# Streaming the expert weights in 1 MB pieces instead of 2 MB pieces, in a decoder layer with 32 experts

## The chip, the cores and the metric

The kernel runs on one core of a Trainium2 chip. The metric is the device time of one execution in microseconds (us). Before the change the median of three runs is 1193.68 us (1193.01 to 1194.25).

## The reference

One decoder layer over 256 tokens of width 1024, in float32: two kinds of attention side by side, a cross-attention into 256 memory tokens, and a mixture of 32 experts, with a layer norm after each. The change touches only the experts:

```python
def moe_ffn(h, w_router, b_router, w_mlp1, b_mlp1, w_mlp2, b_mlp2):
    logits = (xt @ w_router + b_router)
    top_val, top_idx = lax.top_k(logits, TOP_K)          # 4 of 32
    top_w = jax.nn.softmax(top_val, axis=-1)
    ...
    for e in range(N_EXPERTS):
        hid = clamped_swiglu(xt @ w_mlp1[e] + b_mlp1[e])  # 1024 x 2048
        y = y + combine[:, e:e + 1] * (hid @ w_mlp2[e] + b_mlp2[e])   # 1024 x 1024
```

An expert's weights are 8.39 MB (`w_mlp1`, "up") and 4.19 MB (`w_mlp2`, "down"): 12.58 MB for each of 32 experts, 402.7 MB in all, each byte used once.

## The kernel before

The kernel is written engine by engine, with semaphores between the engines. The first 270 us are attention and routing. Then every engine runs a loop over the experts.

**The ring.** The weights land in `ring`, 20 places of 8 KB on each of 128 partitions (20 x 1.05 MB). Before, a piece fills two places (2.10 MB): 4 up pieces and 2 down pieces make an expert, and the ring has 10 slots. Partition p of an up piece holds the rows 2p and 2p+1 of a block of 256 rows, which lie side by side in memory (16 KB); a down piece holds four neighbouring rows of 4 KB in a partition (16 KB).

**The order of the loads.** SyncE (SP) issues all of them from one queue. It waits, for each piece, until the slot is free, and then issues; what stands behind a waiting issue waits too. In the attention part the ring's memory is still used for other tiles, and `free_place` says what each place waits for. Some pieces are issued between the `w_raw` loads of the attention's weights (`EARLY`); the rest follow them in the order of `PLACE`. The last place, 19, holds `h` and is free only when the first expert's tokens are gathered.

From then on a piece goes to a slot when TensorE (PE) has used what was in it. For the experts written out one by one (`PEELED` of them, and the loads of one expert more) the whole ring is used: load n waits for the use of piece n - `NSLOT`. From there a hardware loop (`sp.Fori(PEELED + 1, E)`) takes over, and it uses only the last `PIECES` slots, from `STEADY` on: there the load of piece k of expert e waits until piece k of expert e - 1 is used (`wait_piece_used`). The other slots stay unused from then on. Before, the loop begins with the loads of expert 10 (experts are counted from 0).

**One expert on PE** (`serve`): bias rows into two banks (L825); 32 up matmuls of 64 token slots (L839; each is two instructions, 64 in all, and `g` = 0, 1 fill the two halves of the array's columns side by side); then `exchange`: two transposes of the weights with which the previous result goes back to the tokens (L807) and `scatter` (L795), which adds the previous expert's result to four accumulators; then `gather`, 48 small matmuls that pick the next expert's tokens (L786); four transposes of the hidden activations (L852), a bias (L857) and 16 down matmuls (L864, 32 instructions). Meanwhile DVE computes the clamped SwiGLU (L1469 to L1480) and copies `back` (L1484), the operand of the next scatter; ACT takes the sigmoid (L1127), copies the gathered tokens (L1115), the turned activations (L1131) and the result `y_e` (L1133).

`scatter` before works on half the rows: the two column halves of the result lie in the partition halves of `y_e`, so for g = 0 and g = 1 it contracts over 64 partitions each, and the two use different row halves of the array.

After the last expert come a last scatter, a layer norm on DVE and POOL (L1177 to L1191) and the output.

Of the kernel before, what the change touches and what calls it, by code (L numbers as in the profile page):

```python
# [28 lines left out]
ds = bass.ds  # L29

P = 128
D = 1024
S = 256
NT = S // P
KC = D // P
# [10 lines left out]
SLOTS = 64  # L46
# [8 lines left out]

PIECES = 6
UP_PIECES = 4
NSLOT = 10  # L60
PEELED = 9
STEADY = PIECES * PEELED % NSLOT
LAG = PEELED - PIECES * PEELED // NSLOT - 1
assert STEADY + PIECES == NSLOT


PLACE = [12, 10, 8, 14, 16, 6, 4, 2, 0, 18]

EARLY = {35: 1, 58: 1}


UNITS = 4
# [73 lines left out]
def decoder_layer(nc, a):  # L146
# [4 lines left out]
    with ExitStack() as ctx:  # L151
        def sb(name, shape, dt=F32):
            return ctx.enter_context(nc.sbuf_tensor(name, shape, dt))
# [3 lines left out]

        banks = [ctx.enter_context(nc.psum_tensor(f"bank{i}", [P, 512], F32)) for i in range(8)]

        ring = sb("ring", [P, 2 * NSLOT, 2048])  # L160
        ring_at = nc.sbuf_base - (2 * NSLOT) * 8192

        def at_place(name, shape, dt, place):

# [38 lines left out]
        aT = shared.rearrange("p (j n) -> p j n", j=GROUP)  # L203
        x_e = shared[:, 0:512].rearrange("p (c n) -> p c n", c=KC)
        y_e = shared[:, 512:1024]
        back = shared[:, 1024:1024 + S].rearrange("p (t n) -> p t n", t=NT)

        bias_parts = sb("bias_parts", [96, 3 * D], BF16)
        pick_w = sb("pick_w", [P, NT, P])
# [111 lines left out]

        def expert_src(e, k):

            if k < UP_PIECES:
                r = 2 * P * k
                return a["w_mlp1"][0, ds(e, 1), r:r + 2 * P, :].rearrange("a (p c) n -> p (a c n)", c=2)
            r = 4 * P * (k - UP_PIECES)
            return a["w_mlp2"][0, ds(e, 1), r:r + 4 * P, :].rearrange("a (p c) n -> p (a c n)", c=4)

        def slot(k):  # L330
            return ring[:, PLACE[k]:PLACE[k] + 2, :].rearrange("p a n -> p (a n)")

        def take_part(eng, part, t):

# [8 lines left out]
        def _(sp):  # L343
# [41 lines left out]
                    sp.wait_ge(gathered, 1)  # L385

            def load(e, k, at):
                sp.dma_start(slot(at), expert_src(e, k)).then_inc(piece_in[at], 16)

            def wait_piece_used(before, k):  # L390


                if k == UP_PIECES - 1:
                    sp.wait_ge(up_done, before + 1)
                elif k == PIECES - 1:
                    sp.wait_ge(down_done, before + 1)
                else:
                    sp.wait_ge(pieces_used, before * (PIECES - 2) + (k + 1 if k < UP_PIECES else k))

            def prefetch(slots):  # L400

                for at in slots:
                    free_place(PLACE[at])
                    free_place(PLACE[at] + 1)
                    load(at // PIECES, at % PIECES, at)

            ahead = 0
# [103 lines left out]
        def _(pe):  # L511
# [268 lines left out]
            def gather():  # L780

                for c in range(KC):
                    for n in range(6):
                        t, part = n // 3, n % 3
                        at = 2 * P * (c // 2) + c % 2
                        mm = pe.matmul(xg[:, SLOTS * c:SLOTS * (c + 1)], h_parts[:, t, part, at:at + 2 * P - 1:2],  # L786
                                       pick[:, t, :], start=(n == 0), stop=(n == 5))
                mm.then_inc(gathered, 1)

            def scatter(last):  # L790

                for t in range(NT):
                    for g in range(2):
                        rows = slice(64 * g, 64 * g + SLOTS)
                        mm = pe.matmul(acc[t][g][:, :], back[rows, t, :], y_e[rows, :], start=False, stop=last)  # L795
                        if last:
                            mm.then_inc(all_added, 1)
                if not last:
                    mm.then_inc(scattered, 1)
# [16 lines left out]
            def serve(now, nxt, piece, first=False, gather_early=False):  # L816

                pe.wait_ge(hot_ready, now)  # L820
                pe.wait_ge(up_read, now)
                for n in range(2):
                    for g in range(2):
                        col = 1024 * g + 512 * n
                        pe.matmul(up[n][64 * g:64 * g + SLOTS, :], hot[:, :], bias_parts[:, col:col + 512],  # L825
                                  start=True, stop=False)
                if first:
                    for t in range(NT):
                        pe.wait_ge(part_ready[t], 3)
                    pe.wait_ge(pick_ready, 1)  # L830
                    gather()
                pe.wait_ge(x_e_ready, now)
                for k in range(KC):
                    if k % 2 == 0:
                        at = piece(k // 2)
                    for n in range(2):
                        for g in range(2):
                            col = 2048 * (k % 2) + 1024 * g + 512 * n
                            mm = pe.matmul(up[n][64 * g:64 * g + SLOTS, :], x_e[:, k, :],  # L839
                                           slot(at)[:, col:col + 512], start=False, stop=(k == KC - 1))  # L840
                    if k % 2:
                        mm.then_inc(pieces_used if k < KC - 1 else up_done, 1)
                    if k == 0 and gather_early:
                        gather_next(nxt)
                exchange(now)
                if not gather_early:
                    gather_next(nxt)

                pe.wait_ge(hid_ready, now)
                pe.wait_ge(back_ready, nxt)  # L850
                for q in range(4):
                    mm = pe.transpose(ty[:, P * q:P * (q + 1)], glu[:, q:512:4], ident)  # L852
                mm.then_inc(hid_turned, 1)

                pe.wait_ge(hidT_ready, now)
                for g in range(2):
                    mm = pe.matmul(ty[64 * g:64 * g + SLOTS, :], hot[:, :],  # L857
                                   bias_parts[:, 2 * FF + 512 * g:2 * FF + 512 * (g + 1)], start=True, stop=False)
                mm.then_inc(hot_used, 1)
                for u in range(2):  # L860
                    at = piece(UP_PIECES + u)
                    for c in range(4):
                        for g in range(2):
                            mm = pe.matmul(ty[64 * g:64 * g + SLOTS, :],  # L864
                                           hidT[:, P * c + 64 * u:P * c + 64 * u + SLOTS],
                                           slot(at)[:, D * c + 512 * g:D * c + 512 * (g + 1)],
                                           start=False, stop=(u == 1 and c == 3))
                    mm.then_inc(pieces_used if u == 0 else down_done, 1)

            def early_piece(e):  # L870

# [265 lines left out]
        def _(dve):  # L1137
# [321 lines left out]
            with dve.Fori(0, sweeps) as s:  # L1459
                with dve.Fori(0, E) as e:  # L1460
                    now = dve.snap(s * E + e + 1)
                    nxt = dve.snap(now + 1)
                    dve.wait_ge(gathered, now)
                    choose(e + 1)

                    dve.wait_ge(up_done, now)
                    for n in range(2):
                        hid = banks[n][:, :].rearrange("p (j c) -> p j c", c=2)
                        last = dve.tensor_scalar(glu[:, S * n:S * (n + 1)], hid[:, :, 0], LIMIT, None, ALU.min)  # L1469
                    last.then_inc(glu_ready, 1)  # L1470
                    for n in range(2):
                        hid = banks[n][:, :].rearrange("p (j c) -> p j c", c=2)
                        last = dve.tensor_scalar(lin[:, S * n:S * (n + 1)], hid[:, :, 1], LIMIT, -LIMIT, ALU.min, ALU.max)
                    last.then_inc(up_read, 1)
                    dve.wait_ge(up_read, nxt)
                    dve.scalar_tensor_tensor(out=lin, in0=lin, scalar=1.0, in1=glu, op0=ALU.add, op1=ALU.mult)\
                        .then_inc(act_ready, 1)
                    dve.wait_ge(act_ready, now)
                    dve.wait_ge(sig_ready, now)
                    dve.tensor_tensor(glu, lin, sig, ALU.mult).then_inc(hid_ready, 1)  # L1480

                    dve.wait_ge(turned, now)
                    dve.wait_ge(scattered, now)
                    dve.tensor_copy(back[:, :, :], banks[2][:, 0:S].rearrange("p (t n) -> p t n", t=NT))\  # L1484
                        .then_inc(back_ready, 1)
                    choose_weighted(e + 1)
                    dve.wait_ge(hot_used, now)
                    mark(e + 1)

                dve.wait_ge(pick_w_ready, s * E + E + 1)  # L1490
                dve.tensor_scalar(pos[:, :, :], pos[:, :, :], -float(SLOTS), None, ALU.add).then_inc(pos_moved, 1)
                dve.wait_ge(pos_moved, s + 1)
# [32 lines left out]
```

## Time and profile before

| | us |
|---|---|
| median of 3 runs | 1193.68 |
| the profiled execution, its own time | 1193.01 |
| its span (first to last instruction) | 1191.2 |
| PE busy | 1085.8 (91% of the span) |
| DVE busy | 326.1 (27%) |
| ACT busy | 261.4 (22%) |

The 40 slices of the page are 29.8 us each. From the eleventh slice to the last but one the DMA engines are 9 tenths or more busy and move 426 to 430 GB/s; in the attention part they move 137 to 290 GB/s. PE is 8 to 9 tenths busy nearly everywhere, at a granted clock of 9 tenths or more. "Busy" for PE counts overlapping instructions once; the mean of one instruction is longer than the distance between two, as they are pipelined. A row of the chain names the work that ended last and released the next.

### The profile page before, as it was taken

The page shows a single profiled execution, that of the slowest core. Times are in us where ns is not written, and L with a number is a line of the kernel's source. Part 1 is how long each engine was busy: PE and PEld are TensorE (multiplying, and loading weights), DVE is VectorE, ACT ScalarE, POOL GpSimd, SP SyncE. Part 2 cuts the span into 40 slices and gives each one's busy share as a digit, 9 for nine tenths or more (in the row PEclk, how much of TensorE's full clock was granted, in tenths as well). Part 3 has the DMA queues.
Part 4 walks back from the last instruction along what each step waited for, and adds up shares of the span by engine and source line. Part 5 has one row for each costly group of instructions (what it writes and reads, how often), then busy time and mean ns, then how long its engine had stood idle before and what let it go on. Part 6 is the DMA issues. An engine that isn't in the chain of part 4 may idle for free.

```text
span 1191.2 us, 16168 instructions
## 1 busy us (share of the span) xinstructions
PE 1085.8 (91%) x6675; PEld 524.6 (44%) x6675; DVE 326.1 (27%) x709; ACT 261.4 (22%) x420; POOL 27.2 (2%) x39
## 2 busy tenths in 40 slices
PE   7899999989999999999988888888888888888895
PEld 5788899853333333333333333333333333333331
DVE  4785686562111121111111111111111111111114
ACT  3565656431111111111111111111111111111110
POOL 4000010020000000000000000000000000000000
PEclk9999999989999999999999999999999999999998
DMA  9844557679999999999999999999999999999994
GB/s 290 273 147 137 200 168 262 250 283 367 427 430 427 426 428 427 427 427 429 429 428 427 430 427 429 429 428 429 428 428 430 427 429 429 427 429 429 427 428 182
DMA packets 48499, 446.01 MB, mean 374 GB/s; under 512 B 4640, under 2 KB 4768, under 8 KB 23792
## 3 DMA queue, kind: packets, MB, share of 16 engines
q1 hardware_dynamic: 46784, 439.80, 89.3%
q0 software_dynamic: 1680, 5.70, 1.7%
q8 instruction: 27, 0.44, 0.1%
q14 instruction: 8, 0.07, 0.0%
HBM read 444.43 MB, written 1.05 MB: 374 GB/s over the span
## 4 chain that ended last, share of the span: by engine, by line
DMA 47%; PE 45%; DVE 3%; ACT 3%; issue 1%; POOL 0%; SPq 0%; DVEq 0%; ACTq 0%
DMA ring<-in_w_mlp 45%; PE bank L839 19%; PE bank L864 6%; PE bank L530 4%; PE bank L531 4%; PE bank L532 4%; PE bank L795 2%; DMA w_raw<-in_w_in 1%; PE bank L786 1%; DVE w_split L1160 1%; PE bank L714 1%; PE bank L698 1%; ACT work L1115 1%; DVE h L1191 1%; ACT v L1131 1%
## 5 line engine op out<-in xcount | busy, mean ns | idle before, releaser
L839 PE MATMUL bank<-ring,work 128*64 128x512 f32 x2048 | 454.1, 594 | 50.2 <-DMA ring<-in_w_mlp 49.5
L839 PEld LDWEIGHTS bank<-ring,work 128*64 128x64 f32 x2048 | 140.0, 136 | 345.2 <-issue 240.1
L864 PE MATMUL bank<-ring,v 128*64 128x512 f32 x1024 | 225.1, 592 | 0.0
L1469 DVE TENSOR_SCALAR v<-bank 128x256 f32<-128x256 f32 x64 | 24.2, 420 | 690.7 <-PE bank L839 690.7
L864 PEld LDWEIGHTS bank<-ring,v 128*64 128x64 f32 x1024 | 71.6, 137 | 132.1 <-issue 129.7
L1127 ACT ACTIVATE v<-v 128x512 f32<-128x512 f32 x32 | 20.1, 629 | 478.1 <-DVE v L1469 478.1
L1160 DVE TENSOR_TENSOR w_split<-w_raw,w_split 128x1024 fp32r<-128x1024 f32 x64 | 76.0, 1221 | 39.3 <-ACT w_split L931 38.7
L931 ACT ACTIVATE w_split<-w_raw 128x1024 fp32r<-128x1024 f32 x64 | 65.7, 1055 | 51.7 <-PE bank L532 35.7
L1133 ACT ACTIVATE work<-bank 128x512 f32<-128x512 f32 x32 | 19.1, 597 | 236.1 <-PE bank L864 236.1
L795 PE MATMUL bank<-work 64*128 64x512 f32 x264 | 65.6, 615 | 0.7 <-ACT work L1133 0.7
L786 PEld LDWEIGHTS bank<-pick,work 128*128 128x128 bf16 x1584 | 48.1, 98 | 24.7 <-issue 24.7
L530 PE MATMUL bank<-w_split,left 128*128 128x512 f32 x128 | 52.1, 407 | 6.6 <-DVE w_split L1160 6.6
L786 PE MATMUL bank<-pick,work 128*128 128x64 bf16 x1584 | 52.0, 193 | 0.0
L531 PE MATMUL bank<-w_split,left 128*128 128x512 f32 x128 | 51.5, 402 | 0.0
L532 PE MATMUL bank<-w_split,left 128*128 128x512 f32 x128 | 51.3, 401 | 0.0
L1127 ACT ACT_TABLE_LOAD x32 | 41.1, 1283 | 1.1 <-issue 0.5
L1115 ACT ACTIVATE work<-bank 128x512 f32<-128x512 f32 x33 | 19.7, 596 | 75.8 <-PE bank L786 75.8
L857 PE MATMUL bank<-bias_parts,hot 96*64 96x512 bf16 x64 | 13.0, 403 | 22.0 <-ACT v L1131 22.0
L795 PEld LDWEIGHTS bank<-work 64*128 64x128 f32 x264 | 22.7, 186 | 22.5 <-issue 20.9
L484 POOL TENSOR_TENSOR ln_s<-ln_s,half 128x1 f32<-128x1 f32 x8 | 7.1, 886 | 1059.2 <-DVE ln_s L1181 1059.2
L530 PEld LDWEIGHTS bank<-w_split,left 128*128 128x128 f32 x128 | 24.9, 195 | 13.0 <-DVE w_split L1160 3.9
L532 PEld LDWEIGHTS bank<-w_split,left 128*128 128x128 f32 x128 | 25.0, 196 | 5.4
(200 smaller groups left out, 921.2 us busy)
## 6 DMA issues: line engine op xcount, KB each, us to landing
ring<-in_w_mlp SPq DMA_DIRECT2D x192, 2048.0 KB, 24.0
w_raw<-in_w_in SPq DMA_DIRECT2D x24, 512.0 KB, 6.9
w_raw<-in_w_mem_kv SPq DMA_DIRECT2D x16, 512.0 KB, 4.5
w_raw<-in_w_mix_out SPq DMA_DIRECT2D x8, 512.0 KB, 6.0
w_raw<-in_w_mem_q SPq DMA_DIRECT2D x8, 512.0 KB, 6.8
w_raw<-in_w_mem_o SPq DMA_DIRECT2D x8, 512.0 KB, 4.8
h<-in_x SPq DMA_DIRECT2D x4, 256.0 KB, 5.0
mem_o<-in_mem POOLq DMA_DIRECT2D x2, 512.0 KB, 7.6
```

The lines of the kernel that those rows point to most:

```text
L530: pe.matmul(out, stationary[0], moving[0], start=start, stop=False)
L531: pe.matmul(out, stationary[1], moving[0], start=False, stop=False)
L532: return pe.matmul(out, stationary[0], moving[1], start=False, stop=stop)
L786: mm = pe.matmul(xg[:, SLOTS * c:SLOTS * (c + 1)], h_parts[:, t, part, at:at + 2 * P - 1:2], pick[:, t, :], start=(n == 0), stop=(n == 5))
L795: mm = pe.matmul(acc[t][g][:, :], back[rows, t, :], y_e[rows, :], start=False, stop=last)
L839: mm = pe.matmul(up[n][64 * g:64 * g + SLOTS, :], x_e[:, k, :], slot(at)[:, col:col + 512], start=False, stop=(k == KC - 1))
L864: mm = pe.matmul(ty[64 * g:64 * g + SLOTS, :], hidT[:, P * c + 64 * u:P * c + 64 * u + SLOTS], slot(at)[:, D * c + 512 * g:D * c + 512 * ( ...
L931: act.activation(w_split[:, u % SPLIT, 0], w_raw[:, u % RAW], ACT.Copy).then_inc(high_ready, 1)
L1115: act.activation(x_e[:, :, :], banks[3][:, :].rearrange("p (c n) -> p c n", c=KC), ACT.Copy)\
L1127: act.activation(sig, glu, ACT.Sigmoid, scale=SW_ALPHA).then_inc(sig_ready, 1)
L1160: dve.tensor_tensor(w_split[:, u % SPLIT, 1], w_raw[:, u % RAW], w_split[:, u % SPLIT, 0].bitcast(F32), ALU.subtract).then_inc(low_ready, 1)
L1469: last = dve.tensor_scalar(glu[:, S * n:S * (n + 1)], hid[:, :, 0], LIMIT, None, ALU.min)
```

## The change

A piece becomes 1.05 MB and fills one place. An expert is 12 pieces (8 up, 4 down), the ring has 20 slots. An up piece is 128 rows, one row of 8 KB in each partition; a down piece is 256 rows, and a partition holds row p and row p + 128, two runs of 4 KB that do not lie side by side. The loads of experts 0 to 4 use the whole ring (`PEELED` is 4), and the loop begins with expert 5. The order of the places and `EARLY` are rewritten for single places.

With whole rows in a partition, the gather takes neighbouring columns of `h_parts` instead of every second one, and the transposes of the hidden activations take neighbouring columns instead of every fourth. `back` becomes twice as wide, [128, 2, 256]: for each g one half of the partitions holds the weights and the other half stays zero, so that the scatter contracts over all 128 partitions. DVE fills it with two copies instead of one.

```diff
-PIECES = 6
-UP_PIECES = 4
-NSLOT = 10
-PEELED = 9
+PIECES = 12
+NSLOT = 20
+PEELED = 4
...
-EARLY = {35: 1, 58: 1}
+EARLY = {35: 2, 43: 1, 58: 2}
...
-        back = shared[:, 1024:1024 + S].rearrange("p (t n) -> p t n", t=NT)
+        back = shared[:, 1024:1536].rearrange("p (g n) -> p g n", g=2)
...
-            if k < UP_PIECES:
-                r = 2 * P * k
-                return a["w_mlp1"][0, ds(e, 1), r:r + 2 * P, :].rearrange("a (p c) n -> p (a c n)", c=2)
-            r = 4 * P * (k - UP_PIECES)
-            return a["w_mlp2"][0, ds(e, 1), r:r + 4 * P, :].rearrange("a (p c) n -> p (a c n)", c=4)
+            if k < KC:
+                return a["w_mlp1"][0, ds(e, 1), P * k:P * (k + 1), :].rearrange("a p n -> p (a n)")
+            r = 2 * P * (k - KC)
+            return a["w_mlp2"][0, ds(e, 1), r:r + 2 * P, :].rearrange("a (c p) n -> p (a c) n", c=2)
...
-                        at = 2 * P * (c // 2) + c % 2
-                        mm = pe.matmul(xg[:, SLOTS * c:SLOTS * (c + 1)], h_parts[:, t, part, at:at + 2 * P - 1:2],
+                        mm = pe.matmul(xg[:, SLOTS * c:SLOTS * (c + 1)], h_parts[:, t, part, P * c:P * (c + 1)],
...
-                        rows = slice(64 * g, 64 * g + SLOTS)
-                        mm = pe.matmul(acc[t][g][:, :], back[rows, t, :], y_e[rows, :], start=False, stop=last)
+                        mm = pe.matmul(acc[t][g][:, :], back[:, g, P * t:P * (t + 1)], y_e[:, :],
+                                       start=False, stop=last)
...
-                    if k % 2 == 0:
-                        at = piece(k // 2)
+                    at = piece(k)
...
-                    mm = pe.transpose(ty[:, P * q:P * (q + 1)], glu[:, q:512:4], ident)
+                    mm = pe.transpose(ty[:, P * q:P * (q + 1)], glu[:, P * q:P * (q + 1)], ident)
...
-                    dve.tensor_copy(back[:, :, :], banks[2][:, 0:S].rearrange("p (t n) -> p t n", t=NT))\
-                        .then_inc(back_ready, 1)
+                    for g in range(2):
+                        last = dve.tensor_copy(back[64 * g:64 * g + SLOTS, g, :], banks[2][64 * g:64 * g + SLOTS, 0:S])
+                    last.then_inc(back_ready, 1)
```

The first place where the order shows the change is SP's queue where the written-out loads end and the loop begins; `ring<-in_w_mlp1` is the load of an up piece, `in_w_mlp2` of a down piece, `pieces_used` counts what PE has used. Before (the last rows of expert 9's loads, then the loop, and its first load, of expert 10):

```order
L388 DMA ring<-in_w_mlp1 128x4096 [waits down_done]
L388 DMA ring<-in_w_mlp2 128x4096 [waits pieces_used] x2
L429 UNCONDITIONAL_BRANCH
L429 ISA
L388 ISA [waits pieces_used]
L388 DMA ring<-in_w_mlp1 128x4096
L398 REGISTER_ALU
```

After the change (the last rows of expert 4's loads, then the loop, and its first loads, of expert 5):

```order
L387 DMA ring<-in_w_mlp1 128x2048 [waits down_done]
L387 DMA ring<-in_w_mlp2 128x2x1024 [waits pieces_used] x4
L427 UNCONDITIONAL_BRANCH
L427 ISA
L387 ISA [waits pieces_used]
L387 DMA ring<-in_w_mlp1 128x2048
L397 REGISTER_ALU
L387 ISA [waits pieces_used]
L387 DMA ring<-in_w_mlp1 128x2048
```

The loop has moved from the loads of expert 10 to those of expert 5, and a load is half as wide.

The second place is PE's down half of an expert (transposes of the hidden activations, bias, down matmuls); `piece_in` is the arrival of a slot's piece. Before:

```order
L852 MATMUL bank<-const,v 128x128 [waits back_ready,hid_ready]
L852 MATMUL bank<-const,v 128x128 x3
L857 MATMUL bank<-bias_parts,hot 64x512 [waits hidT_ready]
L857 MATMUL bank<-bias_parts,hot 64x512
L864 MATMUL bank<-ring,v 64x512 [waits piece_in4]
L864 MATMUL bank<-ring,v 64x512 x7
L864 MATMUL bank<-ring,v 64x512 [waits piece_in5]
L864 MATMUL bank<-ring,v 64x512 x7
```

After:

```order
L847 MATMUL bank<-const,v 128x128 [waits back_ready,hid_ready]
L847 MATMUL bank<-const,v 128x128 x3
L852 MATMUL bank<-bias_parts,hot 64x512 [waits hidT_ready]
L852 MATMUL bank<-bias_parts,hot 64x512
L860 MATMUL bank<-ring,v 64x512 [waits piece_in0]
L860 MATMUL bank<-ring,v 64x512 x3
L860 MATMUL bank<-ring,v 64x512 [waits piece_in1]
L860 MATMUL bank<-ring,v 64x512 x3
L860 MATMUL bank<-ring,v 64x512 [waits piece_in2]
L860 MATMUL bank<-ring,v 64x512 x3
L860 MATMUL bank<-ring,v 64x512 [waits piece_in3]
L860 MATMUL bank<-ring,v 64x512 x3
```

The matmuls are the same in number and order; PE waits and reports twice as often. The scatter stands as before, four matmuls into banks of 512 columns.

## Rows read from the trace of the kernel before

**Rows 1.** The page: DMA share and GB/s in 40 slices, packets, SP's queue.
```profile
DMA  9844557679999999999999999999999999999994
GB/s 290 273 147 137 200 168 262 250 283 367 427 430 427 426 428 427 427 427 429 429 428 427 430 427 429 429 428 429 428 428 430 427 429 429 427 429 429 427 428 182
DMA packets 48499, 446.01 MB, mean 374 GB/s; under 512 B 4640, under 2 KB 4768, under 8 KB 23792
...
ring<-in_w_mlp SPq DMA_DIRECT2D x192, 2048.0 KB, 24.0
```

**Rows 2.** The chain that ended last (start us, us, what), an expert at 376 us.
```profile
376.52 13.73 PE bank L839 x64
...
390.63 1.92 PE bank L795 x8
392.55 1.52 PE bank L786 x48
...
394.09 0.60 ACT work L1115
394.69 0.57 ACT v L1131
...
395.71 6.87 PE bank L864 x32
...
403.01 2.14 PE bank L839 x9
```

**Rows 3.** The same chain, 505 to 600 us and near the end.
```profile
508.94 13.73 PE bank L839 x64
...
549.34 25.25 DMA ring<-in_w_mlp
...
1132.54 3.68 PE bank L839 x16
1136.36 25.50 DMA ring<-in_w_mlp
1161.90 3.68 PE bank L839 x16
```

**Rows 4.** Windows: us, busy of PE PEld DVE ACT POOL, PEclk, DMA share, GB/s.
```profile
265.00:270.00 5.00, 4.23 (x61) 2.42 (x61) 4.50 (x19) 2.06 (x3) 0.52 (x1) 1.00 0.00 0
270.00:275.00 5.00, 4.63 (x22) 1.63 (x24) 0.42 (x2) 1.60 (x2) 0.00 (x0) 1.00 0.81 288
275.00:280.00 5.00, 5.00 (x26) 1.72 (x24) 0.00 (x0) 0.00 (x0) 0.00 (x0) 1.00 0.98 364
280.00:285.00 5.00, 5.00 (x26) 1.66 (x24) 0.63 (x2) 0.00 (x0) 0.00 (x0) 1.00 1.02 436
```

**Rows 5.** SP's issues of ring pieces: at place 19, first reuse, the loop's first.
```profile
269.78 0.33 SPq L388 DMA_DIRECT2D ring<-in_w_mlp  x1
274.07 0.33 SPq L388 DMA_DIRECT2D ring<-in_w_mlp  x1
512.57 0.35 SPq L388 DMA_DIRECT2D ring<-in_w_mlp  x1
```

**Rows 6.** A window in which only `w_raw` loads (runs of 2 KB) move.
```profile
38.00:43.00 5.00, 3.21 (x8) 2.57 (x9) 3.68 (x3) 3.56 (x5) 0.00 (x0) 0.69 1.05 386
```

**Rows 7.** Timeline: 4 instructions of a full-array float32 matmul; the scatter's 8.
```profile
261.77 1.98 PE L752 MATMUL bank<-h,diag 128*128 128x512 f32 x4
...
1165.85 1.99 PE L795 MATMUL bank<-work 64*128 64x512 f32 x8
```

**Rows 8.** Timeline of the end, after the last up piece.
```profile
1168.39 0.42 DVE L1484 COPY work<-bank 128x256 f32<-128x256 f32 x1
...
1168.95 0.72 PE L852 MATMUL bank<-const,v 128*128 128x128 f32 x4 [1.11 <-DVE work L1484]
...
1179.50 1.30 DVE L1177 BATCH_NORM_STATS2 stats<-bank 128x6 f32<-128x512 f32 x2 [8.08 <-PE bank L795]
```

More of the change, by code:

```diff
@@ L64 @@
 assert STEADY + PIECES == NSLOT
-PLACE = [12, 10, 8, 14, 16, 6, 4, 2, 0, 18]
-EARLY = {35: 1, 58: 1}
+PLACE = [12, 13, 16, 10, 11, 8, 9, 7, 14, 15, 17, 5, 6, 4, 0, 1, 2, 3, 18, 19]
+EARLY = {35: 2, 43: 1, 58: 2}
 UNITS = 4
@@ L158, in decoder_layer @@
         banks = [ctx.enter_context(nc.psum_tensor(f"bank{i}", [P, 512], F32)) for i in range(8)]
-        ring = sb("ring", [P, 2 * NSLOT, 2048])
-        ring_at = nc.sbuf_base - (2 * NSLOT) * 8192
+        ring = sb("ring", [P, NSLOT, 2048])
+        ring_at = nc.sbuf_base - (NSLOT) * 8192
         def at_place(name, shape, dt, place):
@@ L322, in expert_src @@
         def expert_src(e, k):
-            if k < UP_PIECES:
-                r = 2 * P * k
-                return a["w_mlp1"][0, ds(e, 1), r:r + 2 * P, :].rearrange("a (p c) n -> p (a c n)", c=2)
-            r = 4 * P * (k - UP_PIECES)
-            return a["w_mlp2"][0, ds(e, 1), r:r + 4 * P, :].rearrange("a (p c) n -> p (a c n)", c=4)
+            if k < KC:
+                return a["w_mlp1"][0, ds(e, 1), P * k:P * (k + 1), :].rearrange("a p n -> p (a n)")
+            r = 2 * P * (k - KC)
+            return a["w_mlp2"][0, ds(e, 1), r:r + 2 * P, :].rearrange("a (c p) n -> p (a c) n", c=2)
         def slot(k):
-            return ring[:, PLACE[k]:PLACE[k] + 2, :].rearrange("p a n -> p (a n)")
+            return ring[:, PLACE[k], :]
         def take_part(eng, part, t):
@@ L387, in load @@
             def load(e, k, at):
-                sp.dma_start(slot(at), expert_src(e, k)).then_inc(piece_in[at], 16)
+                dst = slot(at) if k < KC else slot(at).rearrange("p (c n) -> p c n", c=2)
+                sp.dma_start(dst, expert_src(e, k)).then_inc(piece_in[at], 16)
             def wait_piece_used(before, k):
-                if k == UP_PIECES - 1:
+                if k == KC - 1:
                     sp.wait_ge(up_done, before + 1)
@@ L397, in wait_piece_used @@
                 else:
-                    sp.wait_ge(pieces_used, before * (PIECES - 2) + (k + 1 if k < UP_PIECES else k))
+                    sp.wait_ge(pieces_used, before * (PIECES - 2) + (k + 1 if k < KC else k))
             def prefetch(slots):
@@ L403, in prefetch @@
                     free_place(PLACE[at])
-                    free_place(PLACE[at] + 1)
                     load(at // PIECES, at % PIECES, at)
@@ L833, in serve @@
                 for k in range(KC):
-                    if k % 2 == 0:
-                        at = piece(k // 2)
+                    at = piece(k)
                     for n in range(2):
                         for g in range(2):
-                            col = 2048 * (k % 2) + 1024 * g + 512 * n
+                            col = 1024 * g + 512 * n
                             mm = pe.matmul(up[n][64 * g:64 * g + SLOTS, :], x_e[:, k, :],
                                            slot(at)[:, col:col + 512], start=False, stop=(k == KC - 1))
-                    if k % 2:
-                        mm.then_inc(pieces_used if k < KC - 1 else up_done, 1)
+                    mm.then_inc(pieces_used if k < KC - 1 else up_done, 1)
                     if k == 0 and gather_early:
@@ L859, in serve @@
                 mm.then_inc(hot_used, 1)
-                for u in range(2):
-                    at = piece(UP_PIECES + u)
-                    for c in range(4):
+                for u in range(4):
+                    at = piece(KC + u)
+                    for i in range(2):
+                        c = 2 * u + i
                         for g in range(2):
                             mm = pe.matmul(ty[64 * g:64 * g + SLOTS, :],
[L865 to L868, printed above, removed]
+                                           hidT[:, P * (c % 4) + 64 * (c // 4):P * (c % 4) + 64 * (c // 4) + SLOTS],
+                                           slot(at)[:, D * i + 512 * g:D * i + 512 * (g + 1)],
+                                           start=False, stop=(c == KC - 1))
+                    mm.then_inc(pieces_used if u < 3 else down_done, 1)
             def early_piece(e):
```

## The prediction

> **What bounds the kernel now.** I read the slices of the page first [rows 1]. From the eleventh slice to the last but one the DMA engines are full and the rate stands at 426 to 430 GB/s; the whole expert part looks alike there, though it has two regimes. The chain shows them. Up to about 535 us PE sets the pace: each expert starts 26.49 us after the one before (376.52 to 403.01), an unbroken row of PE and two ACT copies [rows 2]. From 549 us on the chain is one long DMA entry of 25.5 us and 3.68 us of PE for the last up piece, again and again, 29.36 us apart (1132.54 to 1161.90) [rows 3]. An expert's 12.58 MB in 29.36 us are 428.6 GB/s: here PE waits for weights. PE begins with a full ring and is 2.9 us per expert faster than the DMA, which eats that lead in ten experts.
>
> So the end is set by the DMA alone: when it begins to run without a gap, at what rate, and what follows the last up piece (1161.90 to the end of the span at 1191.2, 29.3 us, all PE, ACT, DVE and output). PE's speed matters in one way only: a slot is loaded again when PE has used it. The windows show where the DMA last stood still: 0 GB/s from 265 to 270, and it resumes with SP's issue at 269.78 [rows 4, 5]. By 280 it has moved 5 x 288 + 5 x 364 = 3.26 MB, which take 7.6 us at full rate; the issue is 10.2 us earlier, so a resumption costs 2.6 us. Check of the model: 181 pieces of 2.10 MB from there to the last up piece, each 29.36 / 6 = 4.893 us, are 885.7 us; 269.78 + 2.6 + 885.7 = 1158.1, and the trace has 1161.9. I carry the missing 3.8 us as a residue, in proportion.
>
> **Where the DMA will stand still: the start of the loop.** The loop that issues the steady loads uses only 12 of the 20 places, and its load of a piece waits until the same piece of the expert before is used. That does no harm as long as PE is at this point before the DMA has run out of written-out loads. Before, the loop begins with expert 10: SP issues its first piece at 512.57, 3.6 us after PE starts expert 9 at 508.94 [rows 3, 5]. The DMA has then moved 18.9 MB (nine pieces) plus 240 us x 0.4286 = 102.9 MB, 121.8 of 125.8 MB issued: 4 MB, some 9 us, are left. PE came 9 us early.
>
> After the change the loop begins with expert 5, and PE gains on the DMA only expert by expert, so it comes late. The DMA: 19 places are loaded by the time the experts start (18 before, since place 18 no longer waits for place 19), and 41 pieces remain of the 60 written out, 25 up and 16 down. With the durations worked out below they take 62.1 + 41.0 = 103.1 us, so the queue is empty at 269.8 + 2.6 + 103.1 = 375.5. PE: expert 4 starts at 376.52 before [rows 2]. Four scatters lie in front of it, each now 1.7 us longer (next part), which makes 383.4; its first piece is one eighth of 13.73 us, 1.7, and with 0.2 for the report (512.57 against 508.94 + 3.43) the first load of the loop is issued at 385.3. Data flows in full from 387.9: the DMA engines idle for some 12 us. Nothing that was gained before (the extra megabyte of 2.4 us, the finer reuse of slots) survives this, since both only bring the queue to its empty end sooner. A second, small gap follows: expert 5's first down piece waits for expert 4's first down piece, used at 383.4 + 13.75 + 7.15 + 1.7 + 0.2 = 406.2, in full flow at 408.8, while eight up pieces are through at 407.8: 1.0 us. After that the slots are always ready sooner than the DMA, PE needing 28.2 us per expert and the DMA 30.1, and from about expert 13 on PE waits for each last up piece.
>
> **The rate.** Before, a run in DRAM is 16 KB per partition; 192 x 128 of them are the 24.7 thousand packets of 8 KB and more [rows 1]. After, up pieces have runs of 8 KB and down pieces of 4 KB: 128 packets per engine and expert instead of 48. The trace has no full stretch of either, so I take them between two rows: 2 KB runs, 386 GB/s [rows 6], are 84.9 ns per packet on each of 16 engines; 16 KB runs at 428.6 GB/s are 611.6 ns. A straight line gives 9.6 ns per packet and 0.0367 ns per byte: 310.6 ns for 8 KB, 160.1 ns for 4 KB. An up piece (8 packets per engine) takes 2.485 us, a down piece (16) 2.562, an expert 19.88 + 10.25 = 30.13 us, 0.77 more than now. The bounds: nothing at all (29.36) if the lower rate of the 2 KB rows comes from their wide pitch and not from their number; and, if it comes from the number of DMAs instead (0.52 MB in 1.358 us, 2.10 MB in 4.893), 2.536 us for a 1.05 MB piece and 30.43 per expert. I take the line through both rows.
>
> The Trainium skill, DMA: Bandwidth & Descriptors, has in its section on the iDMA fabric a load stream in 1 MiB DMAs of 4 KiB rows at 408.7 GB/s; no stretch of this trace shows that, and my line gives 409 for 4 KB runs. The same page, under Why small descriptors are slow, names a fixed overhead of about 3 cycles per packet, which at its fabric clock of 850 MHz is an estimated 3.5 ns, a third of mine: 80 more packets would then cost 0.3 us per expert, and the sum would be near 1214. The row at 386 GB/s speaks against so little.
>
> **PE, DVE and the tail.** The scatter goes from half the rows to all of them. A float32 matmul over the full array is two instructions; two such matmuls take 1.98 us, as long as the scatter's four at half rows, 1.99 [rows 7], because these run in pairs on two row halves. Four on the full array take twice that; of the chain's 1.92 some 0.2 is start-up, so +1.7 us per expert. Its bounds are 0 and +1.99. In the middle experts it lies beside nothing: PE goes on to the gather, ACT's two copies and the down matmuls in a row [rows 2], 26.49 becomes 28.2, and it counts only up to the first load of the loop, four times. The contiguous gather and transposes I cost at nothing: the gather's 1.52 us for 48 matmuls is issued at 32 ns each, and the transposes lie under the ACT copy; a gain would be a few tenths per expert. DVE's second copy of 0.4 us hides under the gather. Twice the waits on PE are 0 to 0.1 us each; the early megabyte between `w_raw` loads falls where the slices show 168 to 200 GB/s, so 0, at most 2.5 us, and both shift all that follows.
>
> The tail of 29.3 us: after the last up piece PE has 4 matmuls less to do, 3.68 - 1.84 = -1.8. In the last expert no gather covers the scatter: the transposes at 1168.95 wait for DVE's copy at 1168.39 [rows 8]; the scatter now ends 3.9 us after the up part, two copies of 0.76 follow, the transposes start 4.9 instead of 3.4 us after it, +1.5. The last scatter no longer gives two banks at once, +0.25 before the layer norm. Together 0, so 29.3.
>
> **The sum.** 385.3 + 2.6 + 1.0 for the gaps; from expert 5's first to expert 31's last up piece 26 x 30.13 + 19.88 = 803.3; residue 3.8 x 803 / 886 = 3.4; tail 29.3: a span of 1224.9. The profiled execution took 1.8 more than its span (1193.01, 1191.2), and the median lies 0.7 above it: 1227.4, I say 1227. Of the 33.5 us, 20.4 are the rate and 13 the loop's gaps with what they cancel.
>
> **The rivals.**
> - *Packets cost little* (0.16). The loop's gap as above, the rate as now: 26 x 29.36 + 19.57 = 782.9, 20.4 less: 1207. Between this and the forecast lies every smaller packet price. The page's overhead of some 3 cycles is one of them, at 1214. For the rival: the 2 KB rows come from a matrix with a wide pitch. Against it: the rate would have to be flat down to 4 KB and then fall by a tenth at 2 KB.
> - *No gap at the loop* (0.04). PE would have to use expert 4's first piece by 373. Even with today's PE it does so at 378.4. Then 241 up and 120 down pieces run on from 272.4: 906.3 + 3.8 makes the last up piece 1182.5 instead of 1195.6: 1214.
> - *The DMAs, not the packets, cost* (0.07): 26 x 30.43 + 20.29 = 811.5, 8.2 more: 1236.
> - *Not slower* (0.03): finer pieces in deeper queues raise the steady rate to the 436 GB/s that a window shows at 280 to 285 [rows 4]. An expert is then 28.86 us, 26 x 28.86 + 19.24 = 769.6, 33.7 less: 1193.7. It decides from 436 on; below, the gap is not paid back. Against it: no slice of 30 us exceeds 430.
> - That the scatter's rows cost nothing moves the loop's start to 378.5: 1220, within the forecast's own range.
>
> **How the numbers follow.** Forecast 0.70, its own range 1217 to 1232. The rivals down to 1207 add up to over 0.1 below it, so the range is 1206 to 1233; it leaves out 1236 and the not-slower case. A difference under 0.2% (2.4 us) can't be told from none. Faster 0.02, the same 0.03, slower 0.95.
>
> **What would show it.** The GB/s row with 0 in windows between 376 and 385 us, and SP's issue at about 385 with a wait for PE before it; without it the second rival holds. The DMA rate from 420 to 1150 us at 417 to 418 GB/s and the experts 30.1 us apart; 428 there and 29.4 apart is the first rival, 413 the third. The scatter's 8 instructions at 3.7 us and 28.2 us from expert to expert before 383. The forecast is wrong if PE never shows a wait for the ring before the end, or if the rate is above 425.

## The result and the profile after

The changed kernel takes 1223.05 us in the median of four runs (1222.7 to 1226.18) against 1193.7: a ratio of 1.0252, 95% interval 1.0234 to 1.027. It is 2.5% slower; the forecast was 1227, in a range of 1206 to 1233. The profiled execution took 1223.87 us, with a span of 1221.9. The ratio gives +30.1 us and the medians +29.4; one of the four executions, at 1226.18, makes the difference.

The page of the changed kernel, the rows that answer to [rows 1]:

```profile
DMA  9844566869997999999999999999999999999995
GB/s 291 281 137 149 192 221 227 308 233 402 418 417 286 394 417 419 418 418 417 418 418 417 418 418 417 418 418 418 418 418 417 418 418 417 418 417 418 417 417 200
DMA packets 92524, 445.91 MB, mean 365 GB/s; under 512 B 7712, under 2 KB 7840, under 8 KB 59632
...
ring<-in_w_mlp SPq DMA_DIRECT2D x384, 1024.0 KB, 20.5
```

Two things differ at a glance. The plateau is 418 GB/s instead of 429, from the eleventh slice to the end; and two slices of it, the thirteenth and fourteenth (367 to 428 us), show 286 and 394. That is the gap at the loop. The windows show where (us, busy of PE, PEld, DVE, ACT, POOL, PEclk, DMA share, GB/s); they answer to [rows 4]:

```profile
295.00:300.00 5.00, 5.00 (x28) 1.63 (x26) 0.00 (x0) 1.88 (x2) 0.00 (x0) 1.00 0.97 365
...
375.00:380.00 5.00, 5.00 (x26) 1.58 (x24) 0.46 (x3) 0.00 (x0) 0.00 (x0) 1.00 0.25 100
380.00:385.00 5.00, 5.00 (x28) 1.76 (x26) 0.00 (x0) 1.88 (x2) 0.00 (x0) 1.00 0.05 7
385.00:390.00 5.00, 5.00 (x26) 1.61 (x24) 0.00 (x0) 0.00 (x0) 0.00 (x0) 1.00 0.90 356
...
405.00:410.00 5.00, 5.00 (x28) 1.64 (x26) 0.00 (x0) 0.60 (x2) 0.00 (x0) 1.00 0.84 271
410.00:415.00 5.00, 5.00 (x26) 1.68 (x24) 0.00 (x0) 1.28 (x1) 0.00 (x0) 1.00 1.01 385
...
420.00:1150.00 730.00, 682.04 (x4064) 253.56 (x4062) 122.94 (x325) 89.87 (x125) 0.00 (x0) 1.00 1.02 418
```

While the DMA stands still, PE is 5.00 of 5 us busy: it works off what lies in the ring, and nothing in PE's own rows betrays that the kernel loses time there. SP's issue that ends the gap, and the chain around it, answer to [rows 5] and [rows 2]:

```profile
383.85 0.36 SPq L387 DMA_DIRECT2D ring<-in_w_mlp  x1
```

```profile
381.94 13.73 PE bank L835 x64
395.67 0.37 PE bank L804 x2
396.04 3.44 PE bank L791 x8
399.48 1.41 PE bank L783 x48
...
400.92 0.60 ACT work L1111
401.51 0.50 ACT v L1127
...
402.46 6.87 PE bank L860 x32
409.33 0.43 PE bank L822 x4
409.76 13.73 PE bank L835 x64
...
1041.62 1.94 PE bank L835 x8
...
1101.88 1.94 PE bank L835 x8
...
1192.61 1.94 PE bank L835 x8
```

Near 400 us an expert is 27.82 us (381.94 to 409.76) and the scatter, L791 now, 3.44 instead of 1.92. Late in the kernel PE waits for the last up piece, of which 8 instructions are left instead of 16; the entries at 1041.62 and 1101.88 are two experts apart, 60.26 us, 30.13 each. The last up piece is there at 1192.61, 30.7 us later than before, and the tail, which is the time from there to the end of the span, is 29.3 us as before. So the whole loss stands ahead of the last up piece, in the DMA.

The plateau of 418 GB/s is a mean of two levels, which this kernel shows apart. In each 30.13 us there are some 10 us at 410 to 411 and some 20 us at 421, the shares that the down pieces (runs of 4 KB) and the up pieces (8 KB) have of an expert's time:

```profile
525.00:535.00 10.00, 10.00 (x49) 3.23 (x46) 0.16 (x1) 0.00 (x0) 0.00 (x0) 1.00 1.02 411
535.00:555.00 20.00, 19.30 (x130) 7.94 (x130) 4.76 (x13) 3.60 (x5) 0.00 (x0) 1.00 1.02 421
555.00:565.00 10.00, 10.00 (x44) 3.50 (x41) 2.27 (x6) 0.63 (x1) 0.00 (x0) 1.00 1.02 411
```

The forecast's line gives 409 for 4 KB and 422 for 8 KB.

### The profile page after: what moved, and what is told of

The parts are those of the page before. It is cut to its first block, busy times and chain, and to the rows that moved or that the text cites. A ratio compares the mean times of both kernels' runs of the same rounds, so it can differ in the third digit from the quotient of the medians.

```text
span 1221.9 us, 16979 instructions
## 1 busy us (share of the span) xinstructions
PE 1133.2 (93%) x6675; PEld 543.4 (44%) x6675; DVE 345.8 (28%) x741; ACT 259.3 (21%) x420; POOL 27.2 (2%) x39
## 3 DMA queue, kind: packets, MB, share of 16 engines
HBM read 444.43 MB, written 1.05 MB: 365 GB/s over the span
## 4 chain that ended last, share of the span: by engine, by line
PE 50%; DMA 24%; SPq 16%; ACT 4%; DVE 3%; issue 2%; POOL 0%; DVEq 0%; ACTq 0%
DMA ring<-in_w_mlp 23%; SPq L387 16%; PE bank L835 14%; PE bank L860 10%; PE bank L791 6%; PE bank L528 4%; PE bank L530 4%; PE bank L529 4%; PE bank L783 2%; DMA w_raw<-in_w_in 1%; ACT work L1111 1%; ACT v L1127 1%; PE bank L852 1%; PE bank L804 1%; DVE w_split L1156 1%
## 5 line engine op out<-in xcount | busy, mean ns | idle before, releaser
L835 PEld LDWEIGHTS bank<-ring,work 128*64 128x64 f32 x2048 | 137.3, 136 | 335.3 <-issue 229.9
L791 PE MATMUL bank<-work 128*128 128x512 f32 x264 | 118.9, 593 | 0.7 <-ACT work L1129 0.7
L791 PEld LDWEIGHTS bank<-work 128*128 128x128 f32 x264 | 47.6, 190 | 48.9 <-issue 47.3
L1481 DVE COPY work<-bank 64x256 f32<-64x256 f32 x64 | 27.0, 422 | 32.1 <-PE bank L791 31.7
L528 PEld LDWEIGHTS bank<-w_split,left 128*128 128x128 f32 x128 | 25.2, 197 | 13.5 <-DVE w_split L1156 4.2
## 6 DMA issues: line engine op xcount, KB each, us to landing
ring<-in_w_mlp SPq DMA_DIRECT2D x384, 1024.0 KB, 20.5
```

The lines of the kernel that those rows point to most:

```text
L528: pe.matmul(out, stationary[0], moving[0], start=start, stop=False)
L791: mm = pe.matmul(acc[t][g][:, :], back[:, g, P * t:P * (t + 1)], y_e[:, :], start=False, stop=last)
```

## The experiments

All against the kernel before on the same chip; where two are compared I use their ratios to it, times 1193.7; such a difference is good to some 3 us either way. The packet theory: each contiguous run costs some 9.6 ns beside its bytes. The DMA-count theory: each DMA costs. The gap theory: the DMA stands still at the start of the loop, because PE comes there late, and the longer scatter makes it later.

**Only the runs.** The kernel before, with 2.10 MB pieces, but the runs of the changed kernel (8 KB in `w_mlp1`, 4 KB in `w_mlp2`), and the contiguous gather and transposes that go with them, which are left out here:

```diff
-                return a["w_mlp1"][0, ds(e, 1), r:r + 2 * P, :].rearrange("a (p c) n -> p (a c n)", c=2)
+                return a["w_mlp1"][0, ds(e, 1), r:r + 2 * P, :].rearrange("a (c p) n -> p (a c) n", c=2)
...
-            return a["w_mlp2"][0, ds(e, 1), r:r + 4 * P, :].rearrange("a (p c) n -> p (a c n)", c=4)
+            return a["w_mlp2"][0, ds(e, 1), r:r + 4 * P, :].rearrange("a (c p) n -> p (a c) n", c=4)
```

> The kernel before with only the layout of the runs changed: 2.10 MB pieces, 6 DMAs per expert and the ring, the loop and the scatter as before, but up pieces in runs of 8 KB and down pieces in runs of 4 KB (with the contiguous gather and transposes that this needs). If packets cost 9.6 ns each: experts 30.1 us apart where the DMA bounds, 418 GB/s, and 121 up pieces of 4.97 us and 60 down pieces of 5.12 instead of 181 of 4.89: +23, about 1217. If it is the number of DMAs that costs: 29.4 us apart, 428 GB/s, 1194. No gap at the loop by either.

Measured: 1217.57 us, ratio 1.0202 (1.0183 to 1.0222). Its windows and its chain:

```profile
512.00:1100.00 588.00, 513.70 (x3174) 184.35 (x3174) 83.54 (x233) 68.93 (x96) 0.00 (x0) 1.00 1.02 418
```

```profile
1064.62 3.68 PE bank L839 x16
...
1094.73 3.68 PE bank L839 x16
```

With 6 DMAs per expert the rate is 418 GB/s and the experts are 30.11 us apart, as with 12. The runs alone make the plateau; the number of DMAs does not enter. Nor does the place of the runs: here an up piece gives each partition two runs that lie 1 MB apart in memory, in the changed kernel one run, at the same rate.

**Only more DMAs, first try.** Each piece by two DMAs of 64 partitions:

```diff
-                sp.dma_start(slot(at), expert_src(e, k)).then_inc(piece_in[at], 16)
+                dst, src = slot(at), expert_src(e, k)
+                for rows in (slice(0, 64), slice(64, P)):
+                    sp.dma_start(dst[rows], src[rows]).then_inc(piece_in[at], 16)
```

> The kernel before with each piece loaded by two DMAs of 64 partitions: 12 DMAs per expert of 1.05 MB, runs of 16 KB and packets per expert as before. If packets cost: 1194, 29.4 us apart, 428 GB/s. If each DMA costs (2.536 us for 1.05 MB): 30.4 us apart, 413 GB/s, about 1226. A further way: 64 partitions reach fewer write ports at a time and the rate falls for a reason of its own; then above 1200 as well, and the change measured, with all 128 partitions, doesn't have it.

Measured: 1751.82 to 2040.44 us in four runs. Its windows:

```profile
400.00:500.00 100.00, 66.03 (x309) 22.27 (x311) 8.63 (x24) 7.33 (x10) 0.00 (x0) 0.78 1.01 221
1000.00:1140.00 140.00, 95.65 (x510) 32.44 (x508) 12.95 (x36) 11.00 (x15) 0.00 (x0) 0.90 1.01 285
```

All 16 DMA engines are busy (1.01) and move half of the bytes or two thirds. Neither theory has this, and the number of DMAs can't be read from it.

**Only more DMAs, second try.** The same, with the even and the odd partitions, against the first try:

```diff
-                for rows in (slice(0, 64), slice(64, P)):
+                for rows in (slice(0, P, 2), slice(1, P, 2)):
```

> The kernel before with each piece loaded by two DMAs of 64 partitions, as in the run at 1750 to 2040 us, but one takes the even and the other the odd partitions instead of the lower and the upper half. If it was the half of the partitions, and with it half of the paths into the memory, that held that run at 213 to 288 GB/s: 428 GB/s and 1194 here. If any DMA of 64 partitions is that slow: again above 1700. If the number of DMAs costs 0.18 us each: 1226.

Measured: 1193.18 us, ratio 0.9992 (0.998 to 1.0003).

```profile
600.00:1000.00 400.00, 357.43 (x2250) 131.80 (x2248) 60.44 (x168) 49.46 (x68) 0.00 (x0) 1.00 1.01 429
```

Twice the DMAs at half the size, with runs of 16 KB, cost nothing; the DMA-count theory has fallen from both sides. The two tries differ only in which partitions a DMA writes: a lower or upper half in the first, every second one here.

**Only the loop's start.** The kernel before with:

```diff
-PEELED = 9
+PEELED = 4
```

> The kernel before with only the start of the loop moved from the loads of expert 10 to those of expert 5 (PEELED 4). Gap theory: the 21 pieces left are in at 272.4 + 102.8 = 375.2, the first load of the loop is issued when expert 4's first piece is used, 376.5 + 3.6 = 380.1, in full flow at 382.7: 7.5 us idle, and the time 1201. If the loop's place does not matter: 1194.

Measured: 1198.2 us, ratio 1.0029 (1.0011 to 1.0047): +3.5, half of what was expected. The gap is there:

```profile
374.00:376.00 2.00, 2.00 (x14) 0.74 (x12) 0.00 (x0) 0.73 (x2) 0.00 (x0) 1.00 0.25 107
376.00:378.00 2.00, 2.00 (x12) 0.60 (x10) 0.00 (x0) 1.15 (x1) 0.00 (x0) 1.00 0.00 0
378.00:380.00 2.00, 2.00 (x12) 0.70 (x10) 0.00 (x0) 0.00 (x0) 0.00 (x0) 1.00 0.00 0
380.00:382.00 2.00, 2.00 (x12) 0.65 (x10) 0.00 (x0) 0.00 (x0) 0.00 (x0) 1.00 0.94 221
```

Against 429 GB/s these eight microseconds lack 1.5 + 2 + 2 + 1.0 = 6.5. In this execution the expert part began 0.9 us earlier: SP issued the load to place 19 at 268.88 instead of 269.78 [rows 5], and PE reached expert 4 at 375.64 instead of 376.52 [rows 2]. From that issue to the last up piece (1166.21) it took 897.3 us against 892.1 before, 5.2 more. So the gap is real and shows in the end; the last microsecond between 6.5 and 5.2 I can't place.

**The changed kernel without the gap:**

```diff
-PEELED = 4
+PEELED = 9
```

> The changed kernel with the loop back at the loads of expert 10 (PEELED 9), all else as changed. Gap theory: no stretch near 0 GB/s between 376 and 386; the DMA runs from 270 on, and by the sum without a gap the time is 11 to 13 below the changed kernel: 1210 to 1212. PE uses expert 9's first piece at about 522, some 4 us before the written-out loads run out, so a rest of a gap of up to 1 us may stand there. If the gap at 376 is not what costs: 1223.

Measured: 1215.96 us, ratio 1.0176 (1.0159 to 1.0193): 9.1 below the changed kernel by the ratios (7.4 by the medians), not 11 to 13. The gap is gone, but the window at 295 has grown emptier:

```profile
295.00:300.00 5.00, 5.00 (x28) 1.77 (x26) 0.00 (x0) 0.84 (x2) 0.00 (x0) 1.00 0.86 311
375.00:380.00 5.00, 4.72 (x24) 1.71 (x26) 0.67 (x3) 0.23 (x1) 0.00 (x0) 1.00 1.03 422
380.00:385.00 5.00, 5.00 (x28) 1.65 (x26) 0.00 (x0) 1.88 (x2) 0.00 (x0) 1.00 1.01 418
```

**The changed kernel with the scatter of before** (64 partitions for each g, one `back` copy):

```diff
-                        mm = pe.matmul(acc[t][g][:, :], back[:, g, P * t:P * (t + 1)], y_e[:, :],
-                                       start=False, stop=last)
+                        rows = slice(64 * g, 64 * g + SLOTS)
+                        mm = pe.matmul(acc[t][g][:, :], back[rows, t, :], y_e[rows, :], start=False, stop=last)
```

> The changed kernel with the scatter of before (64 partitions for each g, one copy of `back`), the loop as changed. Theory: PE's speed counts up to the loop's first load and in the last expert: 27.8 us from expert to expert become 26.3, SP's first load of the loop comes at 377.8 instead of 383.85, and the tail is 1.7 shorter: 1223 - 6.1 - 1.7 = 1215. If the scatter costs in every expert, 31 x 1.5 = 47 less: 1176. If only the tail counts: 1221.

Measured: 1215.25 us, ratio 1.0172 (1.0156 to 1.0189). SP's first issues of the loop:

```profile
377.58 2.06 SPq L387 DMA_DIRECT2D ring<-in_w_mlp  x2
```

Expected 377.8 and 1215. The scatter costs where the forecast says it costs: not 1.5 us for each of 32 experts, but four times 1.5 at the loop, and in the tail. The last up piece is there at 1185.70, 6.9 us earlier than in the changed kernel. The tail does not show its 1.7 in the profiled execution (29.2 us), since TensorE's clock fell in it, as in the run before (see below); it shows it in the next run (27.5).

**Both** (the edits of the last two together, `PEELED = 9` and the scatter of before):

> The changed kernel with both the loop at expert 10 (PEELED 9) and the scatter of before: what is left is the runs of 8 and 4 KB and the finer pieces. With no gap PE's speed counts in the tail alone: 1.7 below the run with PEELED 9 alone (1216), 1214, and some 2 to 3 below the kernel before with only the runs changed (1217.6), by the half piece after the last arrival. If the scatter counted elsewhere too: below 1210.

Measured: 1211.16 us, ratio 1.0138 (1.0121 to 1.0155), 3 less than expected. Its window at 295 has no hole:

```profile
295.00:300.00 5.00, 5.00 (x28) 1.69 (x26) 0.00 (x0) 1.88 (x2) 0.00 (x0) 1.00 1.02 421
```

So with the long scatter and no gap there is one more loss, 1.3 us at 295 to 300 (311 against 421 GB/s): the ring is full at the start, expert 0's first down piece is used 1.5 us later, and the DMA has to wait for its slot (SP's longest wait for a down matmul between 269 and 300 us is 8.2 us with the long scatter and 6.7 with the short one). In time above the kernel before, the four versions stand so:

| | loop at expert 10 | loop at expert 5 |
|---|---|---|
| scatter of before | +16.5 | +20.5 |
| scatter over 128 partitions | +21.0 | +30.1 |

The loop alone is 4.0, the scatter alone 4.5, both 13.6: together they cost 5 us more than apart. Each of the four numbers is good to some 2 us either way, the excess to some 4. The profiled executions show the same nearer to its cause. From SP's issue of the load to place 19 to the last up piece they take:

| us | loop at expert 10 | loop at expert 5 |
|---|---|---|
| scatter of before | 911.6 (270.73 to 1182.28) | 916.5 (269.21 to 1185.70) |
| scatter over 128 partitions | 913.4 (270.88 to 1184.23) | 922.8 (269.83 to 1192.61) |

That is 4.9 for the loop, 1.8 for the scatter and 11.2 for both, again some 5 more together. With the loop at expert 10 PE comes early enough, and nothing waits there for the four longer scatters; with the loop at expert 5 each of them lengthens the gap.

**A version to beat both.** If a run costs 9.6 ns whatever its length, runs of 32 KB should be better than 16. From the kernel before: up pieces are cut so that a pair of them holds four neighbouring rows in a partition, and from expert 4 on the two neighbouring slots of a pair are filled by one DMA (the order of the places is changed for it). Place 18 is loaded ahead of 19, the very last up piece comes in halves, and `PEELED` is 14.

```diff
-                return a["w_mlp1"][0, ds(e, 1), r:r + 2 * P, :].rearrange("a (p c) n -> p (a c n)", c=2)
+                rows = a["w_mlp1"][0, ds(e, 1), r:r + 4 * P, :].rearrange("a (p c) n -> p (a c n)", c=4)
...
-                for k in range(PIECES):
-                    wait_piece_used(before, k)
-                    load(e, k, STEADY + k)
+                for k in (0, 2):
+                    wait_piece_used(before, k + 1)
+                    load(e, k, STEADY + k, 2)
```

> A version meant to beat both, from the kernel before: up pieces of four neighbouring rows per partition, so that from expert 4 on two neighbouring slots are loaded by one DMA of 4.2 MB in runs of 32 KB (down pieces stay at 16 KB): 32 packets per engine and expert instead of 48. Also place 18 is loaded ahead of place 19, the last up piece of the last expert comes in two halves, and PEELED is 14. Packet theory: 16 x 9.6 ns = 0.15 us less per expert, 29.2 us apart and 431 GB/s, -4.2 in all; up to -1 from place 18, which is limited by the ring being full at the start; -1.8 from the half piece: 1187. If a run above 16 KB gains nothing: 1191. If joined loads leave the DMA idle because they wait for two slots: gaps in the windows and 1195 or more.

Measured: 1194.7 us, ratio 1.0 (0.9989 to 1.001). The rate has risen as it should, but the end has a new bound. Its windows and its chain:

```profile
600.00:1000.00 400.00, 366.35 (x2238) 138.34 (x2238) 60.41 (x168) 49.44 (x68) 0.00 (x0) 0.97 1.00 431
```

```profile
1108.61 21.88 DMA ring<-in_w_mlp
1130.49 0.04 issue
1130.53 8.78 PE bank L898 x32
1139.32 0.37 PE bank L863 x2
...
1152.27 1.72 PE bank L898 x8
1153.99 1.72 PE bank L842 x48
1155.71 12.19 PE bank L898 x56
```

When the last 4.2 MB of expert 30 arrive, 32 instructions are still to be done instead of 16, and the next up part ends at 1167.90 with no wait for the DMA in it. What the rate gained was lost in the last two experts. So the last three are loaded piece by piece again:

```diff
+ALONE = 3
-            with sp.Fori(PEELED + 1, E - 1) as e:
+            with sp.Fori(PEELED + 1, E - ALONE) as e:
```

> The joined version with its last three experts loaded piece by piece (2.1 MB, runs of 16 KB) again. In the joined run the rate was 430 GB/s and the experts 29.25 us apart, but in expert 30 PE had half of its up matmuls (8.78 us, with a dip of the clock) still to do when the last 4.2 MB piece arrived, so expert 31 was done by PE's own pace, at 1167.9, some 6 us after its last bytes could have been used. Theory: the up part of expert 31 ends at 1162 and the time is 1189, -0.4%. If the joined loads cost elsewhere than in the tail: 1194 as before.

Measured: 1190.46 us, ratio 0.9968 (0.9958 to 0.9979): the fastest of all, 0.3% below the kernel before. Its chain at the same place:

```profile
1108.24 23.29 DMA ring<-in_w_mlp
...
1131.57 3.65 PE bank L900 x16
...
1151.62 12.19 PE bank L900 x56
...
1169.00 6.90 PE bank L925 x32
```

The last down part begins at 1169.00, 4.1 us earlier than in the joined version (1173.09). The up part of expert 31 was expected to end at 1162; it ends 12.19 after 1151.62, at 1163.8, so it still goes by PE's own pace. The time is 1.5 us above the expected 1189. This version holds several changes at once. What is shown of the longer runs by themselves is the rate, 431 GB/s against 429; how much of the 0.3% they bring was not measured apart.

## Why the prediction was right, and where it was not

**The bound and its logic held.** The DMA sets the end, and PE's speed counts only up to the loop: with the scatter of before in place the time is 1215.25 where 1215 was expected, and SP's issue 377.6 where 377.8 was.

**The rate held, to a hundredth by luck.** 418 GB/s and 30.13 us per expert were forecast from two rows, [rows 1] and [rows 6], and measured. The run with only the runs changed shows that it is the runs: +24 by its ratio, 23 by the sum. The cheap-packet rival (1207, 428 GB/s), the DMA-count rival (1236) and the not-slower rival (436 GB/s) have all fallen, and so has a scatter that costs nothing (3.44 us against 1.92). The exact match leans on the choice of one window of 5 us in the attention part, the 386 GB/s of [rows 6]. The same window of the changed kernel has 379:

```profile
38.00:43.00 5.00, 3.50 (x8) 2.84 (x9) 4.11 (x4) 3.74 (x6) 0.00 (x0) 0.54 1.04 379
```

With 379 the same line gives 11.4 ns per packet, 30.28 us per expert and some 4 us more at the end. What was measured is (30.13 - 29.36) us / 80 packets = 9.6 ns. The trace of the changed kernel agrees with the load stream that the Trainium skill, DMA: Bandwidth & Descriptors, has in its section on the iDMA fabric (1 MiB DMAs of 4 KiB rows, 408.7 GB/s): its stretches of 4 KB runs have 410 to 411. The overhead of about 3 cycles per packet that the Trainium skill names on the same page, under Why small descriptors are slow, an estimated 3.5 ns at 850 MHz, would have made 1214; the 9.6 ns measured here are nearly three times that.

**The gap's place held, its worth did not.** Forecast were 12.4 us without data from 375.5 on; the windows from 375 to 390 lack 3.8 + 4.9 + 0.7 = 9.4 us at 418, and those from 405 to 415 another 2.2, where 1.0 was forecast: 11.6 against 13.4. The term that was mis-sized is the distance to the no-gap rival, 13 us (1227 against 1214). Counted from SP's issue at place 19 to the last up piece, the forecast has 925.8 us and the rival 912.7 (1195.6 and 1182.5, less 269.8); the profiled executions took 922.8, and 913.4 without the gap, 9.4 apart. So 3.0 of the missing 3.7 us lie in the forecast's own path. By its line the pieces take 906.3 us there; it adds 2.6 for the resumption, 13.4 for the gaps and 3.4 of residue, and measured are 16.5 in all. The gaps were charged 1.8 too high, and of the residue about half was not needed; against that stands a hole of 0.6 that was not charged. Only 0.7 lie on the rival's side. It took the DMA to run without a hole from 270 on, though the same working had said that a full ring has to wait for PE. The hole stands at 295 to 300; it costs 0.6 us in the changed kernel (365 GB/s), where the loop's gap swallows it, and 1.2 to 1.3 without the gap (311 GB/s), where it counts.

From these 9.4 us to the time there are two more steps, and both belong to single executions. The profiled one without the gap began its expert part 1.05 us later (270.88 against 269.83), and its tail took 31.0 us instead of 29.3. There TensorE's granted clock fell to 0.50 of full speed, the lower of its two levels, and the 32 down instructions took 8.59 us instead of 6.90:

```profile
1194.00:1196.00 2.00, 2.00 (x6) 0.49 (x6) 0.00 (x0) 0.00 (x0) 0.00 (x0) 0.50 0.31 125
```

```profile
1192.81 8.59 PE bank L860 x32
```

PE had waited 0.7 us for the turned activations just before; but it waits as long at this point in the changed kernel, at 1.00, so why the clock fell in one and not in the other is not shown. This execution is also the longest of its four (1216.96; the others 1213.73 to 1216.13), so how much of the time of the other three is such a slow tail stays open.

**PE was a little faster than forecast.** The scatter's +1.7 was +1.52 (3.44 against 1.92), the contiguous gather, costed at nothing, gave 0.11 (1.41 against 1.52), and the ACT step behind it 0.07. So the period is 27.82, not 28.2, and the first load of the loop 383.85, not 385.3. That is 1.5 of the 3.0 us by which the last up piece came before its forecast (1192.61 against 1195.6). The other 1.3 us or so by which 1227 was too high are the step from the span to the median: 2.5 us were added, and the median lies 1.15 above the span of the profiled execution.

**The tail.** 29.3 was forecast and 29.3 measured: 1.8 less PE work, paid back by the two `back` copies (L1481, 0.86 us) behind a scatter that no gather covers, and by the last scatter.

**The split of the loss** was given as 20.4 for the rate and 13 for the gaps. The runs say: runs of 8 and 4 KB +24.1; finer pieces, with the half piece in the tail and the megabyte loaded early, back to +16.5; loop and scatter together +13.6. The finer pieces brought 7.6 us by the ratios and 4.8 by the two profiled executions (up piece 3.1 earlier, tail 1.7 shorter); what of the 3.1 is the early megabyte was not measured apart. By the forecast's argument the changed kernel loses that megabyte at the loop, since it only brings the DMA to its empty queue sooner.

## What to carry to other kernels

When a kernel is bound by streaming, the length of the contiguous run per partition is worth a number per packet, and it can be read from two stretches of one trace with different runs, but no better than those stretches are: 386 and 379 GB/s in the same window of two runs make 9.6 and 11.4 ns. A prefetch that changes from a deep to a shallow buffer has a point at which the consumer must already be; compare the consumer's and the transfer's arrival there before moving that point, since the hole shows in no row of the busy engine. And longer runs buy rate in the middle, while the coarser piece that they come in costs time at the end: make the last pieces fine.

## What the runs showed of the hardware

- A contiguous run costs some 9.6 ns beside its bytes in these kernels: 429 GB/s with 16 KB, 421 with 8 KB, 410 to 411 with 4 KB, and 430 to 431 where two thirds of the bytes come in runs of 32 KB. The line gives 422 and 409 for 8 and 4 KB, and 431 for the last (12.58 MB in 29.21 us).
- The number of DMAs costs nothing when the queue is full: 12 instead of 6 per expert left 429 GB/s (ratio 0.9992).
- Which partitions a DMA writes matters far more than its size. Two DMAs for the lower and the upper 64 partitions run at 221 to 285 GB/s, with all 16 engines at a share of 1.01; two DMAs for the even and odd partitions run at 429. I had not thought that one queue full of alternating halves could be so slow. That a half reaches only half of the paths into the memory, as was expected ahead of the second try, fits the 221 (half of 429 is 215) and the second try, but not the 285 later in the same run; what makes them slow stays open.
- In the joined versions the last 32 up instructions, behind the wait, take 7.11 us in about half of the experts and 8.6 to 8.8 in nearly all others, and the mean granted clock is 0.980 and 0.978 against 0.992 before. PE waits up to 3.2 us at a time for a load there, against 1.2 before. After the wait that ends at 1130.49 in the first joined version the clock is 0.50 from 1132 to 1134 us, and 1.00 again from 1136 on. Off the critical path in the middle, it cost 1.7 us in the last but one expert of the first joined version.
